# Block-diagonal matrices of a chunked recurrence kept as 64-column blocks and multiplied in quarters of the PE array

## The diff under test

Only the 64x64 blocks are kept: `m`, `ti`, `ft`, the masks and the blocks in DRAM have 64 columns. Each product with such a matrix becomes two, each with one 64x64 block in its own quarter of the array; in `inner` and `transfers` four quarters work on four blocks. One VectorE operation masks two heads. VectorE's order is changed: `add(s - 1, 1)` now comes ahead of `masked(s, 0)`, and `add(s - 1, 2)` ahead of `masked(s, 1)`. The products of state and query are taken out of `carried` and follow it in `from_state`, which writes another PSUM bank. The masks of the earlier stage are built and multiplied in quarters likewise.

```diff
-    same = i[:, None] // C == i[None] // C
-    c["c_mask_ar"] = np.concatenate([same & (i[:, None] < i[None]), same & (i[:, None] <= i[None])], 1).astype(f)
-    c["c_mask_off"] = (same & (i[:, None] > i[None]) & (i[:, None] // SUB != i[None] // SUB)).astype(f)
+    row, col = i[:, None] % C, np.arange(C)[None]
+    strict, upto = row < col, row <= col
+    c["c_masks"] = np.stack([(row > col) & (row // SUB != col // SUB), upto, strict, upto], 1).astype(f)
...
-                ti = sb(st, "rw_ti", [P, 2, HEADS, P])
-                m = sb(st, "rw_m", [P, 2, 4, 4, P])
+                ti = sb(st, "rw_ti", [P, 2, HEADS, C])
+                m = sb(st, "rw_m", [P, 2, 4, 4, C])
                 rhs = sb(st, "rw_rhs", [P, 4, P])
                 tb = sb(st, "rw_tb", [P, 2, 4, C])
                 tkv = sb(st, "rw_tkv", [P, 2, 2, 4, C])
-                ft = sb(st, "rw_ft", [P, 2, 4, P])
+                ft = sb(st, "rw_ft", [P, 2, 4, C])
...
+                halves = (slice(0, C), slice(C, P))
...
                     def inner(r, pair_):
                         tt, rd = rounds[r]
-                        if pair_:
-                            pe.wait_ge(S("rw_m"), 4 * r + 2)
-                        elif r:
-                            pe.wait_ge(S("rw_m"), 4 * r)
+                        if pair_ or r:
+                            pe.wait_ge(S("rw_m"), 2 * r + pair_)
+                        if pair_ == 0 and r:
                             pe.wait_ge(S("rw_z"), r)
                         c = 2 * rd + pair_
-                        rows = (slice(0, 64), slice(64, P))
-                        for o in range(2):
-                            pe.matmul(ps[:, M0 + o, 0:P], inb[rows[o], tt % 2, c, 0, :], inb[rows[o], tt % 2, c, 2, :],
+                        at = pair_ * 4 * C
+                        tiles = [(halves[o], o, t_) for o in range(2) for t_ in halves]
+                        for rows, o, t_ in tiles:
+                            pe.matmul(ps[t_, M0 + o, at:at + C], inb[rows, tt % 2, c, 0, t_], inb[rows, tt % 2, c, 2, t_],
                                       start=True, stop=True)
-                        for o in range(2):
-                            pe.matmul(ps[:, M0 + o, P:2 * P], inb[rows[o], tt % 2, c, 2, :],
-                                      inb[rows[o], tt % 2, c, 1, :], start=True, stop=True)
-                        for o in range(2):
-                            mm = pe.matmul(ps[:, M0 + o, 2 * P:4 * P], inb[rows[o], tt % 2, c, 3, :],
-                                           inb[rows[o], tt % 2, c, 0:2, :].rearrange("p a b -> p (a b)"),
-                                           start=True, stop=True)
-                            mm.then_inc(S("rw_mat"), 1)
+                        for rows, o, t_ in tiles:
+                            pe.matmul(ps[t_, M0 + o, at + C:at + 2 * C], inb[rows, tt % 2, c, 2, t_],
+                                      inb[rows, tt % 2, c, 1, t_], start=True, stop=True)
+                        for rows, o, t_ in tiles:
+                            mm = pe.matmul(ps[t_, M0 + o, at + 2 * C:at + 4 * C].rearrange("p (a b) -> p a b", a=2),
+                                           inb[rows, tt % 2, c, 3, t_], inb[rows, tt % 2, c, 0:2, t_], start=True, stop=True)
+                        mm.then_inc(S("rw_mat"), 1)
...
                     def right_sides(r):
                         tt, rd = rounds[r]
                         pe.wait_ge(S("rw_tok"), 3 * r + 3)
-                        pe.wait_ge(S("rw_m"), 4 * r + 4)
+                        pe.wait_ge(S("rw_m"), 2 * r + 2)
                         pe.wait_ge(S(f"rw_ti{tt % 2}"), 128 * (tt // 2 + 1))
                         for hh in range(4):
-                            pe.matmul(ps[:, T0, hh * C:(hh + 1) * C], m[:, r % 2, hh, 2, :], tkv[:, r % 2, 1, hh, :],
-                                      start=True, stop=True)
-                            mm = pe.matmul(ps[:, T1, hh * P:(hh + 1) * P], m[:, r % 2, hh, 0, :],
-                                           ti[:, tt % 2, 4 * rd + hh, :], start=True, stop=True)
+                            for t_ in halves:
+                                pe.matmul(ps[t_, T0, hh * C:(hh + 1) * C], m[t_, r % 2, hh, 2, :], tkv[t_, r % 2, 1, hh, :],
+                                          start=True, stop=True)
+                            for t_ in halves:
+                                mm = pe.matmul(ps[t_, T1, hh * C:(hh + 1) * C], m[t_, r % 2, hh, 0, :],
+                                               ti[t_, tt % 2, 4 * rd + hh, :], start=True, stop=True)
                         mm.then_inc(S("rw_kav"), 1)
...
                         src = z[:, r % 2] if i == 0 else xb[:, (i - 1) % 2]
                         for hh in range(4):
-                            mm = pe.matmul(ps[:, X0, hh * P:(hh + 1) * P], ft[:, r % 2, hh, :], src[:, hh, :],
-                                           start=True, stop=True)
+                            for t_ in halves:
+                                mm = pe.matmul(ps[t_, X0, hh * P:(hh + 1) * P], ft[t_, r % 2, hh, :], src[t_, hh, :],
+                                               start=True, stop=True)
                         mm.then_inc(S("rw_xmm"), 1)
...
                     def transfers(r):
                         pe.wait_ge(S("rw_x"), 3 * r + 3)
-                        if r:
-                            pe.wait_ge(S("rw_y"), r)
                         xf = xb[:, 0]
-                        out_ = (slice(0, 64), slice(64, P))
                         for cc in range(2):
...
+                            tiles = [(half, halves[half], halves[o], 2 * cc + o) for half in range(2) for o in range(2)]
+                            place = lambda n: slice(n * P + cc * C, n * P + (cc + 1) * C)
+                            for half, t_, out_, hh in tiles:
+                                pe.matmul(ps[out_, G0 + half, place(0)], xf[t_, hh, 0:C], tb[t_, r % 2, hh, :],
...
-                            wide_ = slice(256 + cc * P, 256 + (cc + 1) * P)
-                            for o in range(2):
-                                pe.matmul(ps[out_[o], G0, wide_], xf[:, 2 * cc + o, 0:C], m[:, r % 2, 2 * cc + o, 1, :],
+                            for half, t_, out_, hh in tiles:
+                                pe.matmul(ps[out_, G0 + half, place(2)], xf[t_, hh, 0:C], m[t_, r % 2, hh, 1, :],
                                           start=True, stop=True)
-                            for o in range(2):
-                                pe.matmul(ps[out_[o], X0, wide_], xf[:, 2 * cc + o, C:2 * C], m[:, r % 2, 2 * cc + o, 1, :],
+                            for half, t_, out_, hh in tiles:
+                                pe.matmul(ps[out_, G0 + half, place(3)], xf[t_, hh, C:2 * C], m[t_, r % 2, hh, 1, :],
                                           start=True, stop=False)
-                            for o in range(2):
-                                mm = pe.matmul(ps[out_[o], X0, wide_], tkv[:, r % 2, 1, 2 * cc + o, :],
-                                               m[:, r % 2, 2 * cc + o, 3, :], start=False, stop=True)
+                            for half, t_, out_, hh in tiles:
+                                mm = pe.matmul(ps[out_, G0 + half, place(3)], tkv[t_, r % 2, 1, hh, :],
+                                               m[t_, r % 2, hh, 3, :], start=False, stop=True)
                         mm.then_inc(S("rw_gmm"), 1)
...
                         mm.then_inc(S("rw_cmm"), 1)
-                        for hh in range(4):
-                            cc, o = hh // 2, 64 * (hh % 2)
-                            o = slice(o, o + 64)
-                            y0 = 256 + cc * P + half * C
-                            mm = pe.matmul(ps[o, G0, y0:y0 + C], state[o, n % 3, 2 * rd + cc, :],
-                                           qb[o, cc, half * C:(half + 1) * C], start=True, stop=True)
-                        if half:
-                            mm.then_inc(S("rw_ymm"), 1)
+
+                    def from_state(r):
+                        tt, rd = rounds[r]
+                        for half in range(2):
+                            for hh in range(4):
+                                cc, o = hh // 2, halves[hh % 2]
+                                y0 = cc * P + half * C
+                                mm = pe.matmul(ps[o, T1, y0:y0 + C], state[o, (2 * tt + half) % 3, 2 * rd + cc, :],
+                                               qb[o, half, cc, :], start=True, stop=True)
+                        mm.then_inc(S("rw_ymm"), 1)
...
-                            act.activation(flat(ft[:, r % 2]), ps[:, T1, :], ACT.Copy).then_inc(S("rw_kf"), 1)
+                            act.activation(flat(ft[:, r % 2]), ps[:, T1, 0:4 * C], ACT.Copy).then_inc(S("rw_kf"), 1)
...
                     def masked(r, pair_):
-                        for hh in range(2 * pair_, 2 * pair_ + 2):
-                            dve.wait_ge(S("rw_mat"), 4 * r + hh + 1)
```

(113 more changed lines are left out.)

## What the kernel has to compute

```python
def rwkv7_scan(r, decay, k, v, a_in, b_in):
    def step(state, inp):
        r_t, w_t, k_t, v_t, a_t, b_t = inp
        sa = jnp.einsum('bhvk,bhk->bhv', state, a_t)
        state = (state * w_t[:, :, None, :] + sa[..., None] * b_t[:, :, None, :]
                 + v_t[..., None] * k_t[:, :, None, :])
        y = jnp.einsum('bhvk,bhk->bhv', state, r_t)
        return state, y
    ...
```

## The kernel as it stood

| | |
|---|---|
| time, median of 3 runs | 2919.64 us (2908.59 to 2922.53) |
| span of the profiled execution | 2906.2 us |
| PE busy in the span | 2675.3 us (92%) |
| VectorE busy in the span | 1484.3 us (51%) |
| ScalarE busy in the span | 1059.0 us (36%) |
| first and last mask of the recurrence's rounds start at | 441.1 and 751.0 us |
| 600 to 760 us: PE, VectorE, ScalarE busy | 144.33, 64.55, 24.81 us |

### One profiled run, no edit

How to read it: one execution, slowest core, us unless ns; L and a number is a source line. 1 busy time by engine, 2 the same in 40 slices (tenths; PEclk the granted TensorE clock), 3 DMA queues, 4 the chain that set the end, 5 groups by cost and what they waited for, 6 DMA issues and landing times. The chain is left out here.

```text
span 2906.2 us, 40430 instructions
## 1 busy us (share of the span) xinstructions
PE 2675.3 (92%) x16354; PEld 2176.5 (75%) x16354; DVE 1484.3 (51%) x2241; ACT 1059.0 (36%) x1874; POOL 364.1 (13%) x363
## 2 busy tenths in 40 slices
PE   7999998999899999998799999998999989949997
PEld 5777777777677788797677778867888877738886
DVE  4225543434373524314845242027666654679997
ACT  4114411111122614314236322115666521237775
POOL 0004400000110000002201000013111011112331
PEclk9999999999999998998899999999999999969999
DMA  7564661212331202304535113210000055269997
GB/s 213 191 215 122 186 204 55 72 39 85 102 102 41 85 15 45 88 1 146 177 116 156 49 40 91 85 60 24 1 1 2 1 174 167 116 253 364 377 378 258
DMA packets 261860, 355.97 MB, mean 122 GB/s; under 512 B 54091, under 2 KB 173027, under 8 KB 260268
## 3 DMA queue, kind: packets, MB, share of 16 engines
q1 hardware_dynamic: 212700, 201.17, 21.6%
q0 software_dynamic: 33744, 127.05, 13.4%
q10 hardware_dynamic: 15232, 25.17, 2.4%
HBM read 281.25 MB, written 76.80 MB: 123 GB/s over the span
## 5 line engine op out<-in xcount | busy, mean ns | idle before, releaser
L231 PE MATMUL ps<-h_hi,st_w_lo 128*128 128x512 f32 x880 | 363.3, 413 | 14.8 <-PEq L822 6.0
L232 PE MATMUL ps<-h_lo,st_w_hi 128*128 128x512 f32 x880 | 346.1, 393 | 0.0
L233 PE MATMUL ps<-h_hi,st_w_hi 128*128 128x512 f32 x880 | 345.9, 393 | 0.0
L228 DVE TENSOR_TENSOR ew_lo<-wraw,ew_hi 128x1024 fp32r<-128x1024 f32 x192 | 223.3, 1221 | 10.1 <-ACT ew_hi L225 8.2
L231 PEld LDWEIGHTS ps<-h_hi,st_w_lo 128*128 128x128 f32 x880 | 167.3, 190 | 66.2 <-issue 34.7
L225 ACT ACTIVATE ew_hi<-wraw 128x1024 fp32r<-128x1024 f32 x192 | 191.6, 1057 | 19.8 <-DMA wraw<-w_e_gate 8.1
L233 PEld LDWEIGHTS ps<-h_hi,st_w_hi 128*128 128x128 f32 x880 | 166.9, 190 | 36.1
L232 PEld LDWEIGHTS ps<-h_lo,st_w_hi 128*128 128x128 f32 x880 | 167.3, 190 | 32.3 <-issue 2.4
L228 DVE TENSOR_TENSOR st_w_lo<-wraw,st_w_hi 128x1024 fp32r<-128x1024 f32 x64 | 90.7, 1418 | 181.5 <-ACT st_w_hi L225 178.3
L231 PE MATMUL ps<-h_hi,w_ring_lo 128*128 128x512 f32 (+1 forms) x336 | 134.7, 401 | 2.5 <-DVE h_lo L228 1.5
L232 PE MATMUL ps<-h_lo,w_ring_hi 128*128 128x512 f32 (+1 forms) x336 | 133.6, 398 | 0.0
(11 more groups left out here) (604 smaller groups left out, 6298.6 us busy)
## 6 DMA issues: line engine op xcount, KB each, us to landing
wraw<-w_in SPq DMA_DIRECT2D x98, 512.0 KB, 5.0
wraw<-w_e_gate SPq DMA_DIRECT2D x64, 512.0 KB, 12.3
wraw<-w_e_up SPq DMA_DIRECT2D x64, 512.0 KB, 14.3
wraw<-w_e_down SPq DMA_DIRECT2D x64, 512.0 KB, 13.8
mod_w<-w_mod POOLq DMA_DIRECT2D x12, 2048.0 KB, 9.7
gates<-st_zo ACTq DMA_DIRECT2D x48, 256.0 KB, 2.0
rw_in<-rw_scan POOLq DMA_DIRECT2D x8, 1280.0 KB, 6.3
wraw<-w_out SPq DMA_DIRECT2D x16, 512.0 KB, 5.9
```

The costliest lines, as they stand in the source:

```text
L228: return dve.tensor_tensor(dst, src, hi.bitcast(F32), ALU.subtract)
L231: pe.matmul(out, a[1], b[0], start=first, stop=False)
L232: pe.matmul(out, a[0], b[1], start=False, stop=False)
L233: return pe.matmul(out, a[0], b[0], start=False, stop=last)
```

## On the chip

Faster: a run takes 2.5% less time than it did.

The kernel takes 2839.95 us (2837.01 to 2843.28), against 2914.11 us for the kernel before in the same comparison: the ratio is 0.9748, with a 95% interval of 0.9725 to 0.9771, that is some 74 us less.

The account below looks back on a forecast made before the run. TensorE was taken to set the pace: nearly all 28 us of waits plus 34 us of its work, less some 8 us, plus 2 us, made about 56 us less, hence 2864 us, range 2836 to 2894.

Parts of the forecast that it names:

- TensorE bounds the recurrence: In the 16 rounds: TensorE, busy 144.3 of 160 us, sets the pace, so shorter work or waits count almost one for one.
- the order of the additions: On VectorE: additions in front, with one 512-element mask for two, remove nearly all 28 us of third-refine and transfer waits.
- the right sides: Eight full-array products a round, 0.23 us each whether 64 or 128 columns: claimed to fall from 1.8 to 0.9 us.
- the transfers: In each round: claimed to fall from 2.63 to 2.0 us, as twelve groups of four quarter products, 0.17 us apart.
- the two inner steps: In each round: claimed to take about 0.6 us less together.
- the refines: In each round: claimed to stay as they are, since 128 columns still stream for each pair of quarters.
- changes of use and new waits: Some 8 us taken off for changes between full and quarter use and waits of ScalarE and VectorE chains.
- the earlier stage's masks: In the stage before the recurrence: claimed to add 2 us to the gain.
- the time ends on the other side: If the two diagonal quarters don't overlap: refines and solutions cost 3 us more a round, about 2940 us; slower 0.04.

## Afterwards

### Why the prediction was right, and where its sizes were off

The change made the kernel some 74 us faster (ratio 0.9748), where 56 us were forecast; the time lies in the forecast range (2836 to 2894 us), only 4 us from its fast end, as nearly all misses pointed the same way. The main cause is TensorE's time in the recurrence: its busy time there fell by 46.7 us (303.1 to 256.4), and its idle time by 28.0 us (30.6 to 2.6). The idle time went because the additions no longer queue behind masks. Of the busy time 5.2 us went with it; the other 41.5 us are gone because products with the two 64x64 blocks of a block-diagonal matrix run at once in two quarters of the array and four blocks in four: one product of 64 columns in one quarter, two in two quarters and four in four each took the same 0.12 us. The gain lies in this stretch, which went from 333.7 to 259.0 us.

- *That TensorE bounds the recurrence, so that work taken from it counts almost in full.* Right. It was busy for 303.1 of 333.7 us and the granted clock was 1.00 before and after; no other engine came into sight. With 42.7 us of its work put back, by sorting products so that neighbours used one quarter, the recurrence grew by 41.5 us.
- *That the order of the additions takes away nearly all of the 28 us of waits.* Right in sum. With nothing but VectorE's order changed in the kernel before, the recurrence lost 27.4 us of idle time and became 32.6 us shorter, and the kernel took 2885.5 us against 2915.62; the idle time undersized the waits by some 5 us. But the order was not alone in it: with the 64-column blocks in quarters and VectorE's old order, idle time fell to 13.9 us as well, since the mask was 0.69 us instead of 1.29 and the inner step ended sooner. The two parts of the change together therefore gave 74.7 us in the recurrence, and not the sum of the 32.6 and 61.8 us that each gave without the other.
- *That the right sides fall from 1.8 to 0.9 us a round.* Nearly: they fell from 1.81 to 1.05 us. The reading behind it, 0.23 us for a full-array product whether it has 64 or 128 columns, is a mean: by the starts in the kernel before a product with 64 columns took 0.17 us (609.84 to 610.01) and one with 128 columns 0.28 us (610.01 to 610.29).
- *That the transfers fall by 0.6 us a round, at 0.17 us for each four products in quarters.* The mechanism was right and the size wrong: they fell by 1.18 us, from 2.63 to 1.45. The 0.17 us was read between the first group and the second (606.66 to 606.83), and the first one in a row costs more. In the kernel before the third already came 0.12 us behind the second (606.95); after, the groups follow each other every 0.12 us, and twelve of these make 1.4 us. That mis-sized term is 9 us in 16 rounds.
- *That the two inner steps save 0.6 us a round and the refines nothing.* Also too small. A refine with the inner step behind it took 2.06 us with full-array blocks and 1.47 us after, so some 1.2 us for the two pairs of a round; both now use quarters, and the inner step's first products start (562.51) ahead of the refine's last ones (562.62). The gate product ahead of a refine takes 0.1 us back: the refine starts 0.33 us behind the last gate product, where a full-array refine that didn't wait started 0.23 us behind it. The first refine and the first solution, which are followed by full-array products, became no shorter (1.02 and 0.98 us, from 0.89 and 0.92).
- *That some 8 us be taken off for changes of use and new waits.* The changes cost about 0.1 us ahead of each of three refines, 5 us in all, and the longer first refine and first solution some 3 us more, but new waits did not come: 2.6 us of idle time were left.
- *That the earlier stage's masks give 2 us.* No more than that shows: the first mask of the recurrence started between 437.6 and 439.7 us in the three traces with 64-column blocks, at 440.3 and 441.1 us in the two with full blocks.
- *That the time ends on the other side if two quarters don't overlap.* They do. With the products of the right sides, the first solution and the refines sorted so that neighbours used one quarter, the recurrence took 300.5 us instead of 259.0, and the kernel 2881.09 us. Even so it stayed under the 2915.62 us of the kernel before, as the waits stayed away (1.4 us idle) and the transfers, which were not sorted, still took 1.45 us.

One part of the change was not run alone: the products of state and query in a place of their own. The two state steps of a round with them took 1.12 us instead of 1.22 (570.60 to 570.88 and 572.75 to 573.59 us after, 612.65 to 613.26 and 615.05 to 615.66 us before), so little of the fall of TensorE's time can be theirs.

The Trainium skill, TensorEngine Tiling (Array Packing), Key Properties, says that different tiles can load weights and multiply in parallel, and that a change of tiling mode drains the engine. The trace agrees with the first in direction: the right sides took 1.78 us with neighbours in one quarter and 1.05 us with neighbours in two. It fits the second: behind a full-array gate product a refine in quarters started after 0.33 us and a full-array refine after 0.23 us, though no run shows that a drain is the reason.

The spans of the two profiled executions differ by 64.9 us only. The stages behind the recurrence, with the same program in every kernel, took between 2131.4 us (in the profile of the kernel before) and 2150.7 us (in one of the experiments), so a span alone would have misled by some 10 us; the stretch of the recurrence doesn't depend on it.

### What to carry to other kernels

The block-diagonal matrices on the full array paid for their zeros twice, in columns streamed and in masks. Their blocks, each in its own quarter, were worth it here, where TensorE sets the pace, because products next to each other use different quarters: the same products sorted the other way took 41.5 us more. Where a step still streamed 128 columns and was followed by full-array products, quarters gave nothing: the first refine took 1.02 us after 0.89, the first solution 0.98 after 0.92. And before a producer is made faster, look at the order of the engine that consumes: moving an addition that PE waits for in front of a mask that it doesn't yet wait for gave 30 us without a product changed.

### What the runs showed of the hardware that had not been expected

Float32 products of 64x64 blocks with 64 columns took the same 0.12 us for one product in one quarter (starts 570.04, 570.16, 570.27), for two in two (567.97, 568.09, 568.21) and for four in four (566.69, 566.81). The number of groups in a row set the time, and not the number of products. In the full array a product with 64 columns took 0.17 us and one with 128 columns 0.28 us, by the distance of the starts (609.84, 610.01, 610.29).
